# The front and the attention units of an eight-core encoder kernel: a new order, other PSUM buffers, and a copy in two halves

### What does this kernel compute?

```python
mod = silu(c) @ ada_w[0] + ada_b[0]            # shift, scale, gate, ... of 1024 each
h = rmsnorm(x, norm1_w[0]) * (1 + scale) + shift
q, k, v = split(h @ attn_w_in)                 # 1024, 128, 128 columns: 16 q heads, 2 kv heads
q, k = rope(q), rope(k)                        # 16 of 64 columns turn with the position
scores = q @ k^T / 8 over 128 keys             # keys of this chunk of 64 and the chunk before
p = exp(scores - m); probs = p / (sum(p) + exp(sink - m))
x = x + gate * ((probs @ v) @ attn_w_out)
```

### What does the change do?

K and q are rotated straight out of PSUM, where ScalarE copied them to SBUF before; q tiles of units 0, 2 and 3 pass through banks 2 and 3 and unit 1's through banks 4 and 5 as before, now held until VectorE has read them. In the front the pieces of the tiles come in another order, and job 3's row products come before part of the pieces that job 2 releases. Each unit's turned probabilities are copied in two halves, one for each kv head, and the output matmuls go by kv head, each half waiting for its copy. Jobs 4 and 5 come earlier, units are in another order on all three engines. The two halves of x are loaded from two queues, and 14 matmuls of a constant stand at the start.

```diff
...
+            WARM = 14
 
             def unit_sync(sp):
                 setup.sync(sp)
                 sp.dma_start(rows_i, rows_in).then_inc(s_pos, 16)
+                load_x(sp, 1, s_x_rest)
+                setup.sync_ident(sp)
+
+            def load_x(eng, i, landed):
                 half = KT * FIRST_WIN // 2
                 xf = x[:].rearrange("p k n -> p (k n)")
-                for i in range(2):
-                    sp.dma_start(xf[:, i * half:(i + 1) * half], x_first[:, i * half:(i + 1) * half])\
-                        .then_inc((s_x, s_x_rest)[i], 16)
-                setup.sync_ident(sp)
+                eng.dma_start(xf[:, i * half:(i + 1) * half], x_first[:, i * half:(i + 1) * half]).then_inc(landed, 16)
...
+            def unit_q_ps(tp):
+                ps = pair[2 if tp == 1 else 1][:].rearrange("p (t n) -> p t n", t=2)[:, :, 0:FIRST_Q]
+                return ps.rearrange("p t (c n) -> p c t n", n=CHUNK)
...
                         elif n >= T_Q + 4:
 
-                            pe.wait_ge(s_kq, T_Q + 1 + (n - T_Q - 4) + (n >= T_Q + 6) * 2)
+                            pe.wait_ge(s_qread, 1 if n < T_Q + 6 else 3)
...
                 def turn(tp):
                     pe.wait_ge(s_probs, tp + 1)
                     if tp == 0:
-                        pe.wait_ge(s_kq, T_Q + 4)
+                        pe.wait_ge(s_qread, 2)
                     else:
 
-                        pe.wait_ge(s_pc, tp)
-                    for b in range(NB):
-                        ins = pe.transpose(unit_turned()[:, b * P:(b + 1) * P], probs1[:, tp % 3, b], ident[:])
-                    ins.then_inc(s_pT, 1)
+                        pe.wait_ge(s_pc, 2 * tp)
+                    for v in range(2):
+                        for b in range(v * NB // 2, (v + 1) * NB // 2):
+                            ins = pe.transpose(unit_turned()[:, b * P:(b + 1) * P], probs1[:, tp % 3, b], ident[:])
+                        ins.then_inc(s_pT, 1)
 
                 def output(tp):
-                    pe.wait_ge(s_pc, tp + 1)
                     if tp == 0:
                         pe.wait_ge(s_vwin, 1)
                     else:
 
                         pe.wait_ge(s_olo, tp)
-                    for j in range(FIRST_CHUNKS):
-                        for v in range(2):
+                    for v in range(2):
+                        pe.wait_ge(s_pc, 2 * tp + v + 1)
+                        for j in range(FIRST_CHUNKS):
                             rows = slice(HEAD * v, HEAD * v + HEAD)
                             b = v * FIRST_CHUNKS + j
                             ins = pe.matmul(UNIT_OUT[rows, j * P:(j + 1) * P], v1_win[:, j, rows],
@@ -1141,6 +1147,8 @@
                     ins.then_inc(s_o, 1)
 
                 setup.tensor(pe)
+                for _ in range(WARM):
+                    pe.matmul(bank(2)[:, 0:P], ones[:], ones[:], start=True, stop=True)
...
-                for b in range(KT // 2):
-                    ada.rows(pe, b, ROWS_PS)
-                    if b == 0:
-                        pe.wait_ge(n_attn.log_ready, 1)
-                    ada.row_columns(pe, b, COLS_PS)
-                    new = range(2 * b, 2 * b + 2)
-                    for n in range(T_K, T_Q + 2 * b if b < 3 else T_Q + 2):
-                        piece(n, new if n < T_Q + 2 * (b - 1) or b == 0 or b == 3 else range(0, 2 * b + 2))
+                ada.rows(pe, 0, ROWS_PS)
+                pe.wait_ge(n_attn.log_ready, 1)
+                ada.row_columns(pe, 0, COLS_PS)
+                for n in (T_K, T_V):
+                    piece(n, range(0, 2))
+                ada.rows(pe, 1, ROWS_PS)
+                ada.row_columns(pe, 1, COLS_PS)
+                for n in (T_Q, T_Q + 1):
+                    piece(n, range(0, 2))
+                for n in range(T_K, T_Q + 2):
+                    piece(n, range(2, 4))
+                ada.rows(pe, 2, ROWS_PS)
+                ada.row_columns(pe, 2, COLS_PS)
+                for n in (T_Q + 2, T_Q + 3):
+                    piece(n, range(0, 4))
+                for n in range(T_K, T_Q + 2):
+                    piece(n, range(4, 6))
+                ada.rows(pe, 3, ROWS_PS)
+                piece(T_Q + 2, range(4, 6))
+                ada.row_columns(pe, 3, COLS_PS)
+                piece(T_Q + 3, range(4, 6))
+                for n in range(T_K, T_Q + 4):
+                    piece(n, range(6, 8))
                 pe.wait_ge(s_ident, 16)
                 pe.wait_ge(ada.mod_ready, ada.made_by_job(3))
-                pe.wait_ge(s_kq, T_V + 1)
+                pe.wait_ge(s_kq, 1)
                 for c in range(FIRST_CHUNKS):
                     ins = pe.transpose(bank(7)[:, c * P:(c + 1) * P], vT1[:, CHUNK * c:CHUNK * c + P], ident[:])
                 ins.then_inc(s_vT, 1)
-                piece(T_Q + 2, new)
-                piece(T_Q + 3, new)
                 piece(T_Q + 4, range(KT))
                 scores(0)
                 piece(T_Q + 5, range(KT))
+                ada.rows(pe, 4, ROWS_PS)
                 scores(1)
                 piece(T_Q + 6, range(KT))
+                piece(T_Q + 7, range(KT))
+                ada.row_columns(pe, 4, ROWS_PS)
+                scores(2)
                 turn(0)
                 output(0)
-                piece(T_Q + 7, range(KT))
-                scores(2)
+                pe.wait_ge(ada.mod_ready, ada.made_by_job(4))
+                ada.rows(pe, 5, ROWS_PS)
+                scores(3)
                 turn(1)
                 output(1)
-                ada.rows(pe, 4, ROWS_PS)
-                scores(3)
+                ada.row_columns(pe, 5, ROWS_PS)
                 turn(2)
                 output(2)
-                pe.wait_ge(s_kq, T_Q + 7)
-                ada.row_columns(pe, 4, COLS_LATE)
-                ada.rows(pe, 5, ROWS_PS)
                 turn(3)
                 output(3)
-                ada.row_columns(pe, 5, COLS_LATE)
 
             def unit_act(act):
...
-                def copy_tile(n):
-                    ws.wait_done(act, n)
-                    src = unit_tile_bank(n)
-                    if n < T_Q:
-                        act.activation((k1_raw, vT1)[n][:], src[:, 0:win], ACT.Copy).then_inc(s_kq, 1)
-                    else:
-                        act.activation(q1[:, :, n - T_Q], by_chunk(src[:, 0:FIRST_Q]), ACT.Copy).then_inc(s_kq, 1)
-
                 def copy_turned(tp):
-                    act.wait_ge(s_pT, tp + 1)
-                    act.activation(probsT1[:], unit_turned(), ACT.Copy).then_inc(s_pc, 1)
+                    for v in range(2):
+                        half = slice(v * NB * P // 2, (v + 1) * NB * P // 2)
+                        act.wait_ge(s_pT, 2 * tp + v + 1)
+                        act.activation(probsT1[:, half], unit_turned()[:, half], ACT.Copy).then_inc(s_pc, 1)
...
+                load_x(act, 0, s_x)
                 setup.scalar(act)
...
-                for n in (T_K, T_V, T_Q, T_Q + 1):
-                    copy_tile(n)
+                ws.wait_done(act, T_V)
+                act.activation(vT1[:], unit_tile_bank(T_V)[:, 0:win], ACT.Copy).then_inc(s_kq, 1)
+                ws.hi_to(act, T_Q + 5)
                 act.wait_ge(s_vT, 1)
                 act.activation(v1_win[:], bank(7).rearrange("p (c n) -> p c n", c=FIRST_CHUNKS), ACT.Copy)\
                     .then_inc(s_vwin, 1)
-                ws.hi_to(act, T_Q + 4)
-                copy_tile(T_Q + 2)
-                copy_tile(T_Q + 3)
-                ws.hi_to(act, T_Q + 6)
-                copy_tile(T_Q + 4)
+                ws.hi_to(act, T_Q + 7)
                 exponents(0)
-                ws.hi_to(act, T_Q + 7)
-                copy_tile(T_Q + 5)
+                ada.copy_row(act, 4, ROWS_PS)
                 exponents(1)
-                copy_tile(T_Q + 6)
                 copy_turned(0)
+                exponents(2)
                 output_hi(0)
-                copy_tile(T_Q + 7)
-                exponents(2)
                 copy_turned(1)
-                output_hi(1)
-                ada.copy_row(act, 4, ROWS_PS)
-                exponents(3)
-                copy_turned(2)
-                output_hi(2)
                 ws.hi_to(act, T_AO)
                 ada.copy_row(act, 5, ROWS_PS)
+                exponents(3)
+                output_hi(1)
+                copy_turned(2)
+                ws.hi_to(act, T_AO + 1)
+                output_hi(2)
                 copy_turned(3)
-                ws.hi_to(act, T_AO + 1)
+                ws.hi_to(act, T_AO + 2)
                 output_hi(3)
                 ws.hi_to(act, T_AO + 3)
...
+                def rotate_from(ps, raw, swapped, flat, c, s, read):
+
+                    st.add(dve.tensor_tensor(swapped, ps, s, ALU.mult))
+                    st.add(dve.tensor_tensor(raw, ps, c, ALU.mult))
+                    st.wait()
+                    if read is not None:
+                        dve.sem_inc(read, 1)
```

(50 more changed lines are left out.)

### Where does the old version spend its time?

The page is one execution under the profiler, slowest core; times in us unless marked ns, Lnnn a source line. Parts: engine busy times, 40 slices in busy tenths (PEclk is TensorE's granted clock), DMA queues, the critical chain, the costliest instruction groups (busy, mean ns, idle before and its releaser), DMA issues.

```text
span 670.7 us, 11563 instructions; the slowest of 8 cores (654.7 to 670.7 us)
## 1 busy us (share of the span) xinstructions
PE 580.9 (87%) x4688; PEld 546.5 (81%) x4688; DVE 419.2 (63%) x762; ACT 292.9 (44%) x563; POOL 11.5 (2%) x14
## 2 busy tenths in 40 slices
PE   6568765678879999999999889879997899999992
PEld 3357763466769999999999879879997799999992
DVE  4552766232379989899898676657985645533332
ACT  5351453541355555555555678961233131111122
POOL 1010100010000000000000000000000000000000
PEclk9678977689769999999999979999988899999997
DMA  8978301787846989899656425369955989998801
GB/s 237 338 264 266 129 0 61 221 283 243 256 168 226 315 293 307 288 296 311 205 187 207 153 73 180 111 214 308 317 214 193 363 262 305 341 356 273 301 25 35
DMA packets 36252, 153.03 MB, mean 228 GB/s; under 512 B 3937, under 2 KB 5473, under 8 KB 30050
## 3 DMA queue, kind: packets, MB, share of 16 engines
q1 hardware_dynamic: 36194, 152.24, 68.8%
HBM read 151.70 MB, written 0.52 MB: 227 GB/s over the span
## 4 chain that ended last, share of the span: by engine, by line
PE 69%; DVE 12%; ACT 9%; DMA 6%; issue 2%; DVEq 0%; ACTq 0%; SPq 0%
PE ps L445 25%; PE ps L454 17%; PE ps L1535 8%; DMA w_raw<-in_w 6%; PE ps L1530 6%; PE ps L649 3%; PE ps L515 3%; DVE w_hi_lo L415 2%; PE ps L598 2%; ACT w_hi_lo L410 1%; ACT unit_probs L1195 1%; PE ps L531 1%; PE ps L1139 1%; ACT L657 1%; DVE AT L1927 1%
## 5 line engine op out<-in xcount | busy, mean ns | idle before, releaser
L445 PE MATMUL ps<-in_hi_lo,w_hi_lo 128*128 128x234 f32 (+3 forms) x1488 | 193.8, 292 | 24.2 <-DVE w_hi_lo L415 8.0
L445 PEld LDWEIGHTS ps<-in_hi_lo,w_hi_lo 128*128 128x128 f32 x1488 | 187.5, 204 | 28.2 <-issue 9.3
L415 DVE TENSOR_TENSOR w_hi_lo<-w_raw,w_hi_lo 128x1024 fp32r<-128x1024 f32 x96 | 115.8, 1224 | 42.2 <-ACT w_hi_lo L410 42.2
L410 ACT ACTIVATE w_hi_lo<-w_raw 128x1024 fp32r<-128x1024 f32 x100 | 102.9, 1049 | 21.1 <-DMA w_raw<-in_w 21.1
L454 PE MATMUL ps<-in_full,w_late 128*128 128x130 f32 x832 | 101.1, 280 | 3.2 <-DVE in_full L675 3.2
L454 PEld LDWEIGHTS ps<-in_full,w_late 128*128 128x128 f32 x832 | 98.5, 195 | 3.5 <-issue 3.3
L1574 ACT ACTIVATE ua<-ps,vec 128x232 f32<-128x232 f32 (+1 forms) x44 | 22.0, 501 | 133.8 <-PE ps L454 63.9
L1535 PE MATMUL ps<-g_hi_lo,w_hi_lo 128*128 128x232 f32 x528 | 62.5, 274 | 1.1 <-DVE g_hi_lo L1606 1.1
L1535 PEld LDWEIGHTS ps<-g_hi_lo,w_hi_lo 128*128 128x128 f32 x528 | 60.6, 192 | 1.5 <-issue 1.4
L1616 DVE SCALAR_TENSOR_TENSOR ua<-ps,vec,ua 128x232 f32<-128x232 f32 (+1 forms) x44 | 17.7, 403 | 42.7 <-ACT ua L1574 42.4
L1530 PE MATMUL ps<-g_full,w_late 128*128 128x128 f32 x352 | 42.5, 275 | 0.0
(11 more groups left out here) (204 smaller groups left out, 668.9 us busy)
## 6 DMA issues: line engine op xcount, KB each, us to landing
w_raw<-in_w SPq DMA_DIRECT2D x108, 512.0 KB, 5.7
w_late<-in_w SPq DMA_DIRECT2D x82, 512.0 KB, 8.3
ada_raw<-in_ada_rows SPq DMA_DIRECT2D x20, 1024.0 KB, 9.8
ada_raw<-in_ada SPq DMA_DIRECT2D x16, 1024.0 KB, 7.4
ada_late_raw<-in_ada SPq DMA_DIRECT2D x12, 1024.0 KB, 7.3
x<-in_x_first SPq DMA_DIRECT2D x2, 640.0 KB, 6.8
out<-x SPq DMA_DIRECT2D x2, 256.0 KB, 2.4
vec<-in_vec SPq DMA_DIRECT2D x1, 176.0 KB, 9.5
```

Of the source, the lines that this page charges most:

```text
L410: act.activation(w_hi[n % W_RING], self.raw(n), ACT.Copy).then_inc(self.hi_ready, 1)
L415: eng.tensor_tensor(w_lo[n % W_RING], self.raw(n), w_hi[n % W_RING].bitcast(F32), ALU.subtract).then_inc(ready, 1)
L445: ins = pe.matmul(ps, a[s][:, k], b[:, k, cut], start=(k == 0 and j == 0), stop=(k == KT - 1 and j == 2))
```

### What were the times without the change?

| what | value |
|---|---|
| time, median of 3 runs | 679.35 us (668.49 to 685.21) |
| time of the profiled execution | 672.37 us |
| its span, slowest core (core 5) | 670.7 us (fastest core 654.7) |
| its mean granted TensorE clock | 0.925 |
| PE busy | 580.9 us, 87% |
| DVE busy | 419.2 us, 63% |
| ACT busy | 292.9 us, 44% |
| DMA | 153.03 MB, mean 228 GB/s |
| PE's share of the chain that ended last | 69% |
| first 15.2 us | x, the norm's squares and sums |
| 15.2 to 72.0 us | jobs 0 to 3 and the pieces of tiles 0 to 5 |
| 72.0 to 134.25 us | tiles 6 to 9, the four units, jobs 4 and 5 |
| from 134.25 us | the out projection with jobs 6 to 9, and the rest |

### Faster or slower?

The kernel now needs 0.77% more time.

The changed kernel takes 674.85 us (median of 12 runs), the kernel before 669.37 us beside it (also 12 runs, the first three of which gave the 679.35 us of the table above). The ratio is 1.0077, with a 95% interval of 1.0047 to 1.0108: within 2%, and on the slower side. In a later measurement beside the kernel before, the same kernel gave 0.999 (0.997 to 1.001). So the change brings no gain, and at worst costs three quarters of a per cent.

A forecast was written before the change was run, and what follows sets the result against it. Up to 134.25 us the prediction took the order in which three engines hand each unit to one another as the bound. Its terms, -10 - 3 - 1 + 4 - 3 = -13 us, gave 666 us, between 655 and 680.

The forecast's parts named there:

- the waits for the turned probabilities would shrink, 10 us: Attention: two TensorE waits for the copy shrink from 6.4 to about 1.5 us, halves start output earlier; 10 us saved.
- job 4's row product would go into idle time, 3 us: Attention: job 4's row product, 3.0 us at 110.39, moves into time in which TensorE stood idle; 3 us saved.
- ScalarE's copies of q, once gone, would give 1 us: Attention: the query copies leave ScalarE, worth 1 us on the path, as VectorE becomes the longest queue.
- the front would lose 4 us: Front: fresh weight tiles after jobs 1 and 2 and a later tile 6 cost 4 us together, after job 3's overlap.
- the out projection would gain 3 us from modulation units fetched earlier: Out projection: TensorE waited 9.5 us for copied rows; modulation units fetched earlier should save 3 of them.
- tile 6 would be late, the more as one rotation step took 2.77 us: Tile 6: VectorE rotates q before making its low part, so it starts later than 73.45; counted within the 4 us.

### Why was the prediction right or wrong?

The forecast was 13 us faster; measured were 5 us slower at first and no difference in a repeat. The range of 655 to 680 us held the 674.85 us, the direction did not hold. The main cause is a wait that the forecast did not have. With K and q rotated straight out of PSUM, tiles 8 and 9 may enter their banks only when VectorE has rotated the q tiles before them, and VectorE did that behind unit 1's maxima; TensorE stood 4.5 us for it and then ran at a lower clock. With that one rotation moved ahead, and nothing else, the kernel took 662.22 us, a ratio to the kernel before of 0.9879 (0.9842 to 0.9917), and the out projection started at 127.7 in place of 133.7 to 134.3 us. Two delays in the front, where the first tiles are multiplied, took the rest of the gain: with the loads of x put back alone the kernel took 665.45 us (0.9919), with the order of the pieces put back alone 666.21 us (0.9936), with both 662.90 us (0.9893).

Up to the out projection the forecast had two parts: 14 us less in the attention (10 + 3 + 1) and 4 us more in the front. As the mean over eight cores, the stretch from the first scores to the out projection went from 56.3 to 49.5 us, so 6.8 us less, and the first scores came 7.5 us later. The attention gave half of what was expected and the front cost almost twice as much. With the early rotation that stretch is 42.8 us, 13.5 us less than before.

Step by step:

- **That the waits for the turned probabilities would shrink, 10 us.** The wait did, and by more: on core 0 it went from 15.0 to 0.7 us. But other waits took its place. All waits of TensorE from the first scores to the out projection went from 19.9 to 15.1 us, and to 10.6 us with the early rotation. The gain does not come from the copy in halves: with the loads, the pieces and the copy all put back, and only the order of units and jobs, the rotation from PSUM and the 14 first matmuls left as changed, the stretch still takes 50.1 us. The halves took a wait of 6.0 us down to 0.7, yet shortened the stretch by only 0.5 to 0.9 us: the units then wait elsewhere.
- **That job 4's row product would go into idle time, 3 us.** The trace speaks against it. The product took 1.92 us in place of 3.0, but it stands ahead of unit 1's scores; VectorE waited 1.80 us for these scores, and behind them came the maxima and the rotation for which TensorE then stood. No run moved the product alone.
- **That ScalarE's copies of q, once gone, would give 1 us, since VectorE becomes the longest queue.** This is the step that failed. The copies had a second task, to free the banks early, and a price for losing it was not in the sum. It was the 4.5 us of waiting on every core and 2.2 us of lower clock after it, and the early rotation took 6.0 to 6.6 us off the start of the out projection. VectorE's queue was not full: on core 0 it stood 7.14 us for unit 2's scores, which stood behind tiles 8 and 9, which stood behind VectorE's rotation. The copies put back alone were not run.
- **That the front would lose 4 us, from fresh tiles whose low part comes last and from tile 6.** The mechanism and about the size were right. At the first pieces after jobs 1 and 2 TensorE waited 4.0 + 0.6 and 4.3 us for low parts, and putting the order back gave 2.8 to 3.4 us. With the loads put back as well, the first scores were still 1.3 us later than before: on core 0 tile 6 waited 3.27 us for its low part in place of 1.47, and its 24 matmuls took 4.57 us in place of 3.13, while a wait of 1.65 us for the rotated q went away.
- **Nothing was said of the loads of x.** The sum put them at nothing, and they cost 3.5 to 4.1 us at the start of the out projection, a little more than the order of the pieces. With the first half of x issued at 0.74 us from ScalarE's queue, the 81.5 KB of parameters landed 4.7 to 6.5 us after their issue on the eight cores, 1.9 to 2.3 us before the change. ScalarE's table loads, the squares and every later step start from them. The 14 matmuls at the start won nothing back as far as the traces show. With the loads of x and the pieces both put back, the norm's sums behind them began later (9.38 us against 8.12 on core 0) and took 4.57 us in place of 6.02, and the first piece is at 24.7 us against 24.1 before the change. No run left them out alone.
- **That the out projection would gain 3 us from modulation units fetched earlier.** Half shown. The 9.5 us of waiting that this was taken from were those of one core; the mean over eight cores was 5.3 us, and 3.8 and 3.5 us in the two profiles of the changed kernel. From the out projection's start to the FFN's, 50.1 us became 47.1 in one profile and 48.6 in the other. Whether the earlier fetch did it was not tested.
- **That tile 6 would be late, the more as one rotation step took 2.77 us.** That long rotation step did not come again. Before, it was the second multiplication, with both inputs in SBUF, beside GpSimd's work. Out of PSUM the multiplications took 0.68 us, and it was the addition at the end of the rotation that met GpSimd: 1.35 us in place of 0.69.
- **The base.** 13 us were taken from the 679.35 us of three runs, but the median of twelve is 669.37, only 3 us above the forecast of 666. That the range held the result is owed to this: 10 us lower, it would have ended at 670 us.

By the out projection's start, the early rotation, the loads and the pieces are worth about 6.3, 3.8 and 3.1 us (against the mean of the changed kernel's two profiles, 134.0 us). The last two together measured 6.7 us. All three at once were not run, so their sum of 13 us is an estimate.

### What carries over to other kernels?

A copy out of a buffer does two things: it makes the data usable and frees the buffer. Before a consumer reads a PSUM bank directly, find where that reader stands in its engine's queue, and set the bank's release ahead of work that can wait; here one exchange of two lines was worth about 1% of the kernel. A small load on which everything waits should be alone at first: look at its time from issue to landing after any change to the queues. Where an engine's pieces are reordered to hide a latency, write beside each piece which operand comes last, its input or its weights. And measure a new order over a stretch that holds the same work before and after: from the first output on, this one seemed to save 14.7 us, and over the whole attention it was 6.8.

### What did the runs show of the hardware?

- **A small load beside a large one from a second queue.** The parameters' 81.5 KB took 1.9 to 2.3 us when the loads of x came behind them in the same queue, and 4.7 to 6.5 us with 640 KB issued at the same moment from ScalarE's queue. "DMA: Bandwidth & Descriptors" of the Trainium skill, section on queues, rings and completion order, says that each DMA engine takes packets from its queues in turn; the trace agrees as far as it goes: both queues moved data in the first 8 us (1.10 and 0.66 MB), and the small load landed together with the first half of x (5.1 and 4.9 us after issues at 0.75 and 0.74).
- **Idle time costs in the clock too.** 48 matmuls of 256 columns took 8.21 us at a mean granted clock of 0.69 after 4.5 us of idle TensorE, and 6.02 us at 1.00 without the idle time.
- **VectorE beside GpSimd.** In the changed kernel (timeline, core 0) GpSimd makes a low part while VectorE ends a rotation, and another while it normalises unit 3. The rotation's addition takes 1.35 us, elsewhere 0.69, and the normalisation 3.21 us, elsewhere 1.22. Each ends a little after GpSimd does.

```profile
76.77 2.38 POOL L415 TENSOR_TENSOR w_hi_lo<-w_raw,w_hi_lo 128x1024 fp32r<-128x1024 f32 x1 [34.25 <-ACT w_hi_lo L410]
...
78.35 1.35 DVE L1298 TENSOR_TENSOR unit_q<-unit_q,unit_q_swap 128x512 f32<-128x512 f32 x1
...
125.92 2.35 POOL L415 TENSOR_TENSOR w_hi_lo<-w_raw,w_hi_lo 128x1024 fp32r<-128x1024 f32 x1 [46.77 <-ACT w_hi_lo L410]
...
126.14 3.21 DVE L1354 TENSOR_TENSOR unit_probs<-unit_probs,unit_inv_den 128x1024 f32<-128x1024 f32 x1
```

  In the kernel before (timeline, core 5) an instruction with one input in PSUM lies wholly within GpSimd's and keeps its 0.69 us:

```profile
132.60 2.37 POOL L415 TENSOR_TENSOR w_hi_lo<-w_raw,w_hi_lo 128x1024 fp32r<-128x1024 f32 x1 [56.35 <-ACT w_hi_lo L410]
...
133.41 0.69 DVE L1340 TENSOR_TENSOR attention_out_hi_lo<-ps,attention_out_hi_lo 128x512 fp32r<-128x512 f32 x1 [4.69 <-ACT attention_out_hi_lo L1214]
```

  By "SBUF — State Buffer" of the Trainium skill, section on the two separate sides, GpSimd and a VectorE instruction with two SBUF inputs exclude each other on a shared port for the whole instruction. By that rule the trace agrees: the two that were held up have both inputs in SBUF, the one that was not has one in PSUM.
